# Weight loads of three chunks of 128 rows instead of four, from the output projection of a hybrid attention layer on

### What is the reference?

```python
D_MODEL, SEQ = 2048, 256
D_FF = -(-8 * D_MODEL // (3 * 256)) * 256          # 5632
xn = rmsnorm(x, attn_norm_g)
proj = xn @ w_in
...
y_mla = o_mla @ w_proj_mla
y_nsa = o_nsa @ w_proj_nsa
h = x + (sig(g_mla) * y_mla + sig(g_nsa) * y_nsa) @ w_out
hn = rmsnorm(h, ffn_norm_g)
out = h + (silu(hn @ w_ffn_gate) * (hn @ w_ffn_up)) @ w_ffn_down
```

### What does the change do?

Tiles from `w_out` on are cut into units of three chunks, and each unit is a load by itself (`alone`), so that it has 6 KB in each partition. A tile of 16 chunks becomes four units of three and one of four; a tile of 44 chunks becomes twelve of three and two of four. The last tile of `w_ffn_down` has 14 units of three and its two single chunks; before it had ten loads of four chunks, one of two, and the two singles. In all, 128 loads become 160.

```diff
+LATE_CHUNKS = 3
...
-        starts = list(range(0, chunks - singles, per_unit)) + list(range(chunks - singles, chunks)) + [chunks]
+        whole = chunks - singles
+        starts = list(range(0, whole, per_unit))
+        if per_unit == LATE_CHUNKS and chunks >= KD:
+            count, over = divmod(whole, per_unit)
+            sizes = [per_unit] * (count - over) + [per_unit + 1] * over
+            starts = [sum(sizes[:n]) for n in range(count)]
+        starts += list(range(whole, chunks)) + [chunks]
         self.units = [Step("unit", ("used",) if plain else ("hi", "lo", "used"), tile=self, chunk=c, m=c1 - c, first=c == 0, last=c1 == chunks, alone=c1 - c < per_unit)
                       for c, c1 in zip(starts, starts[1:])]
+        if per_unit == LATE_CHUNKS and chunks >= KD:
+            for u in self.units:
+                u.about["alone"] = True
...
-    wo = [post_tile(4, "m", [("w_out", n * N, N)], KD, 2) for n in range(NT)]
+    wo = [post_tile(4, "m", [("w_out", n * N, N)], KD, LATE_CHUNKS) for n in range(NT)]
...
-        gate = post_tile(4, "h", [("w_ffn_gate", n * N, N)], KD, 2)
-        up = post_tile(4, "h", [("w_ffn_up", n * N, N)], KD, 2)
+        gate = post_tile(4, "h", [("w_ffn_gate", n * N, N)], KD, LATE_CHUNKS)
+        up = post_tile(4, "h", [("w_ffn_up", n * N, N)], KD, LATE_CHUNKS)
...
-    down = [post_tile(4, "f", [("w_ffn_down", n * N, N)], KF, 2, singles=2 * ((n + 1) * N == OUT_COLS)) for n in range(OUT_COLS // N)]
+    down = [post_tile(4, "f", [("w_ffn_down", n * N, N)], KF, LATE_CHUNKS, singles=2 * ((n + 1) * N == OUT_COLS)) for n in range(OUT_COLS // N)]
```

### What did one profiled run look like?

The page is one execution under the profiler, slowest core; times in us unless marked ns, Lnnn a source line. Parts: engine busy times, 40 slices in busy tenths (PEclk is TensorE's granted clock), DMA queues, the critical chain, the costliest instruction groups (busy, mean ns, idle before and its releaser), DMA issues.

```text
span 969.6 us, 10748 instructions; the slowest of 8 cores (962.7 to 969.6 us)
## 1 busy us (share of the span) xinstructions
PE 816.7 (84%) x4186; PEld 432.8 (45%) x4186; DVE 272.4 (28%) x548; ACT 245.2 (25%) x531; POOL 98.6 (10%) x186
## 2 busy tenths in 40 slices
PE   8989999999999999999999998666665666666665
PEld 5656677766666467676455432211111111111111
DVE  5333534433233344654343221111111010111000
ACT  5513342334333343453233211100000000000000
POOL 2100001532000424333000000000000000000000
PEclk9999999999999999999999999999999999999999
DMA  9999999999999999989999999999999999999995
GB/s 259 284 309 336 322 314 308 294 339 339 328 338 331 330 334 336 319 283 328 331 340 338 328 338 339 339 332 330 342 340 333 329 342 339 334 330 344 341 338 201
DMA packets 49901, 314.07 MB, mean 324 GB/s; under 512 B 5695, under 2 KB 5951, under 8 KB 20987
## 3 DMA queue, kind: packets, MB, share of 16 engines
q1 hardware_dynamic: 49771, 312.87, 97.0%
q10 hardware_dynamic: 80, 0.52, 0.2%
HBM read 313.11 MB, written 0.26 MB: 323 GB/s over the span
## 4 chain that ended last, share of the span: by engine, by line
PE 53%; DMA 43%; DVE 1%; ACT 1%; issue 1%; SPq 1%; DVEq 0%; ACTq 0%
DMA more_raw<-w_half 31%; PE ps L1637 21%; DMA whi_raw<-w_half 9%; PE ps L1627 9%; PE ps L1629 8%; PE ps L1628 8%; PE ps L1755 3%; PE ps L1609 3%; DMA more_raw<-w_shared 2%; PE ps L1792 2%; DMA raw<-w_shared 1%; SPq L917 0%; PE ps L1632 0%; ACT whi L934 0%; DVEq L1176 0%
## 5 line engine op out<-in xcount | busy, mean ns | idle before, releaser
L1637 PE MATMUL ps<-more_raw,hS 128*64 128x512 f32 x416 | 101.6, 609 | 55.0 <-DMA more_raw<-w_half 55.0
L1627 PE MATMUL ps<-whi,xT_hi 128*128 128x384 f32 (+2 forms) x320 | 121.6, 380 | 8.0 <-DVE wlo L1180 5.2
L1629 PE MATMUL ps<-whi,xT_lo 128*128 128x384 f32 (+2 forms) x320 | 117.8, 368 | 0.0
L934 ACT ACTIVATE tmp<-ps 64x512 f32<-64x512 f32 (+2 forms) x71 | 33.3, 470 | 307.9 <-PE ps L1637 306.7
L1637 PEld LDWEIGHTS ps<-more_raw,hS 128*64 128x64 f32 x416 | 26.8, 137 | 124.5 <-DMA more_raw<-w_half 68.5
L1628 PE MATMUL ps<-wlo,xT_hi 128*128 128x384 f32 (+2 forms) x216 | 79.2, 366 | 0.0
L1627 PEld LDWEIGHTS ps<-whi,xT_hi 128*128 128x128 f32 x320 | 61.0, 190 | 39.6 <-issue 28.9
L1180 DVE TENSOR_TENSOR wlo<-raw,whi 128x768 fp32r<-128x768 f32 (+2 forms) x58 | 61.6, 1087 | 59.8 <-ACT whi L934 59.7
L1637 PE MATMUL ps<-raw,hS 128*64 128x512 f32 x192 | 47.3, 612 | 32.1 <-DMA raw<-w_half 30.7
L934 ACT ACTIVATE whi<-raw 128x768 fp32r<-128x768 f32 (+2 forms) x58 | 52.6, 940 | 47.1 <-DMA raw<-w_shared 46.8
L1637 PE MATMUL ps<-more_raw,xS 128*64 128x512 f32 (+2 forms) x296 | 64.2, 560 | 0.0
(11 more groups left out here) (269 smaller groups left out, 1069.6 us busy)
## 6 DMA issues: line engine op xcount, KB each, us to landing
more_raw<-w_half SPq DMA_DIRECT2D x76, 1024.0 KB, 33.9
more_raw<-w_shared SPq DMA_DIRECT2D x48, 1024.0 KB, 12.3
raw<-w_shared SPq DMA_DIRECT2D x41, 1024.0 KB, 11.8
raw<-w_half SPq DMA_DIRECT2D x33, 1024.0 KB, 34.1
raw<-w_shared SPq DMA_DIRECT2D x33, 768.0 KB, 10.5
more_raw<-w_shared SPq DMA_DIRECT2D x22, 768.0 KB, 10.2
whi_raw<-w_half SPq DMA_DIRECT2D x16, 1024.0 KB, 34.2
whi_raw<-w_shared SPq DMA_DIRECT2D x11, 1024.0 KB, 15.4
```

The source lines that it names most:

```text
L934: return nc.scalar.activation(dst, src, ACT.Copy, **kw)
L1627: nc.tensor.matmul(dst, x_hi, w_hi, start=first and not (shared and t), stop=False, skip_group_check=shared)
L1629: ins = nc.tensor.matmul(dst, x_lo, w_hi, start=False, stop=last, skip_group_check=shared)
L1637: ins = nc.tensor.matmul(dst, x, w_hi, start=c0 + c < 2, stop=c0 + c >= tile.chunks - 2, skip_group_check=True)
```

### What were the times without the change?

| | |
|---|---|
| median of 3 runs | 965.05 us (964.95 to 965.05) |
| the profiled execution, span | 969.6 us; its cores 962.7 to 969.6 us |
| TensorE (PE) busy | 84% of the span; in the last 40% of it about 60% to 70% |
| DMA queue of the weights | 97.0% of 16 engines' span, 312.87 MB |
| mean rate of DMA | 324 GB/s |
| loads of 1 MB from `w_half` | 125, 34 us from issue to landing (median) |
| smaller loads from `w_half` | one of 512 KB, two of 256 KB |

### Did it help?

New time over old: 1.0018, so close to no change.

The changed kernel took 967.56 us (median), the kernel before in the same runs 965.59 us. The ratio is 1.0018, with a 95% interval of 1.0011 to 1.0025: about 1.7 us slower.

The account below looks back on a forecast made before the run. The prediction took weight transfers to bound the kernel where the change acts. Terms between -1.4 us at the end and say +1.5 us for packets summed to nothing: 965.5 us, range 962.8 to 970.0 us.

Parts of the forecast that it names:

- -1.4 us at the end: Matmuls behind the last loads: five instead of eight, so up to 1.4 us of 3.70 us could go.
- +1.5 us for packets: Weight loads from the output projection on: about 25% more packets, a small cost of say +1.5 us.
- 8% more packets cost nothing there: 200 to 300 us against 700 to 800 us: 4980 packets moved 33.70 MB, 4612 moved 33.60 MB.
- costs nothing in the stretch itself: Late weights: TensorE waits slightly more, but has 18 us in 50 to spare; counted as nothing.
- The rival: Late weights: each packet costs time, 1.9% of 393 us, giving 972 us; half weight at most, slower overall 0.32.

### Why was the prediction right, and where its sum was not?

The prediction held in its result: 965.5 us in a range of 962.8 to 970.0 us, with "same" the likeliest, and 967.56 us with a ratio of 1.0018 measured. Its sum reached nothing by two terms that cancel (-1.4 us at the end, +1.5 us for packets); both were mis-sized, and the one for the end had the wrong sign. The +1.5 us was an allowance taken from no row. That the time came out in the range is in part luck: both costs are small.

**The main cause of the slowdown is a cost for each packet of the DMA engines, 8.7 ns here.** Each row of a load is one packet, and a packet of 4 bytes follows the rows of a load on each engine. Rows of 6 KB instead of 8 KB, for the same bytes, give each of the 16 DMA engines 256 more rows and 32 more packets of 4 bytes. With both kernels traced on one chip the weights from the output projection on, without their last 8 MB, took 366.62 us instead of 364.27 us: +2.35 us in the mean of eight cores, for 271 more packets on each engine, which is 8.7 ns each. With loads of 512 KB (253 instead of 128, rows of 4 KB, units of TensorE as before) this stretch took 373.56 us, 8.7 ns for each packet more as well, and the kernel 1.0089 times the time of the kernel before. A single pair of traces is a weak witness: in an earlier pair, not taken together, the same stretch was 368.2 us before and 367.8 us with the change, while the times without a trace gave 1.0018.

What the 8.7 ns are made of is not settled. In the traces the median packet of 2 KB took 84 ns, of 6 KB 234 ns and of 8 KB 309 ns, so 9 ns of a packet's duration belong to a packet of any length. But where one engine works alone without a gap, in the last microseconds, the next packet starts 3 to 4 ns before that duration is over: packets of 2, 4, 6 and 8 KB start every 80, 155, 231 and 306 ns, so only about 5 ns are fixed there. All loads have 8 rows for each engine, so a cost for each load instead of each row (78 ns in the stretch) would give the same times; that the mean row of 6 KB is longer than three quarters of one of 8 KB speaks for the rows. And it doesn't go on beyond 8 KB: with the units of three joined to loads of 1.5 MB, with rows of 12 KB, the stretch took 363.79 us, a gain of 1.8 ns for each packet saved.

The Trainium skill's page "DMA: Bandwidth & Descriptors", section "Why small descriptors are slow (HBM only)", names a fixed overhead of about 3 cycles for each packet on trn2; at the 850 MHz of its section "Where 436 GB/s comes from" that is an estimate of 3.5 ns. The kind of cost agrees with the traces; the size is about 5 ns in the gap-free packets and 8.7 ns in the busy stretch.

**The step that failed: "8% more packets cost nothing there".** The prediction compared two stretches of 100 us in one trace (337 GB/s with some rows of 6 KB, 336 GB/s with rows of 8 KB alone) and took equal rates for no cost. At 9 ns a packet the 331 more rows of that stretch are 0.19 us for each of 16 engines, 0.2% of 100 us, which is below one unit of the last digit of that rate. Scaled to the change (4096 more rows, 256 for each engine), the same 9 ns are 2.3 us. A comparison that can't see 0.3% can't rule out a cost that is to be known to 0.2% of the kernel. One trace against another doesn't settle it either: in the first pair of traces, from runs apart, the 100 us from 700 us on showed 336 GB/s before and 338 GB/s after, and in the pair from one chip 342 GB/s and 339 GB/s.

**That packets take longer than their median doesn't hide the cost.** A packet of 8 KB takes 309 ns in the median but 382.6 ns in the mean, so one could think that whatever makes the long ones (the memory, the other cores; not settled here) sets the rate and hides 9 ns. It doesn't: the mean for 6 KB was 289.0 ns and for 4 KB 196.0 ns, where three quarters and half of 382.6 ns with the part of the 9 ns that isn't saved give 289.2 ns and 195.8 ns. The extra time goes roughly with the bytes, and the cost for each packet comes on top. Roughly, as the rows of 8 KB left in the changed kernel took 387.7 ns and those of 12 KB 574.9 ns, both a little more than this rule gives.

**The end got longer, not shorter: +0.4 us instead of up to -1.4 us.** The prediction counted the chunks left for TensorE behind the last late load, five (3+1+1) instead of eight (4+2+1+1), priced them alike, and saved up to 1.4 us of 3.70 us. On one core of the first changed trace just that happened (start us, busy us, what, two records for a chunk; idle time before it in brackets):

```profile
954.04 2.79 PE L1647 MATMUL ps<-more_raw,fS 128*64 128x512 f32 x10 [0.20 <-DMA more_raw<-w_half]
```

The five chunks take 2.79 us, so 0.9 us is saved and not 1.4 us: three chunks take as long as four (below). And from the last weight landed to the end it was 5.73 us on that core too. What the prediction left out is the transfer that went with these matmuls. Before, the last row of the last load of four landed 2.87 us ahead of the last weight (on seven of eight cores), since 512 KB and two times 256 KB followed it. With the change the last row of the last load of three landed 1.62 us ahead, on every core: the load of two chunks, 1.25 us on a single engine, is gone, and TensorE had worked under it. 1.25 us less cover against 0.9 us less work is about +0.35 us (an estimate from these durations), of +0.39 us measured.

How many chunks wait behind the last late load differs (five to fourteen on the cores of the changed kernel), and the end doesn't depend on it (5.73 to 5.79 us). That number comes from the pace of the last loads. At the end one of the 16 DMA engines is behind the others and delivers its rows of the last loads alone. The last microseconds of the changed kernel, on its slowest core in the trace beside the kernel before (us, its length, busy time of PE, PEld, DVE, ACT and POOL, clock, DMA share, GB/s):

```profile
953.00:954.00 1.00, 1.00 (x5) 0.27 (x2) 0.00 (x0) 0.00 (x0) 0.00 (x0) 1.00 0.47 182
...
955.00:956.00 1.00, 1.00 (x6) 0.27 (x2) 0.00 (x0) 0.00 (x0) 0.00 (x0) 1.00 0.07 31
956.00:957.00 1.00, 1.00 (x4) 0.20 (x4) 0.00 (x0) 0.00 (x0) 0.00 (x0) 1.00 0.06 23
```

A share of 0.06 is one engine of 16. In the kernel before such an engine needs 8 rows of 309 ns, 2.47 us, for a load of four chunks, and TensorE, done with one in 1.94 us, waits for each of them (the idle time is in brackets at the end of a line: start us, busy us, what):

```profile
959.24 1.94 PE L1637 MATMUL ps<-more_raw,fS 128*64 128x512 f32 x8 [0.48 <-DMA more_raw<-w_half]
961.72 1.94 PE L1637 MATMUL ps<-more_raw,fS 128*64 128x512 f32 x8 [0.54 <-DMA more_raw<-w_half]
963.49 1.03 PE L1637 MATMUL ps<-whi_raw,fS 128*64 128x512 f32 x4
964.34 1.03 PE L1637 MATMUL ps<-more_raw,fS 128*64 128x512 f32 x4
```

In the changed kernel it needs 8 rows of 234 ns, 1.87 us, for a load of three, and TensorE 1.93 us, so where TensorE is behind it doesn't catch up, and the chain shows eleven chunks without a wait:

```profile
952.17 1.93 PE L1647 MATMUL ps<-raw,fS 128*64 128x512 f32 x6 [0.68 <-DMA raw<-w_half]
954.75 6.55 PE L1647 MATMUL ps<-more_raw,fS 128*64 128x512 f32 x22 [0.65 <-DMA more_raw<-w_half]
```

From the last weight landed to the end it was 5.37 us before and 5.76 us with the change. With loads of three in the last tile alone it was 5.74 us, and with only the last tile put back as it was before 5.38 us, so these 0.4 us come from the last tile.

**A unit of three chunks holds TensorE as long as one of four.** Three chunks (6 records) take 1.93 us, four (8 records) 1.94 us, two (4 records) 1.03 us. The code gives chunks in turn to rows 0 to 63 and 64 to 127 of the result, so four are two pairs and three leave one alone; that the pairing is the reason is read from the code and these three durations, and no run changed the order of the rows. By the Trainium skill's page "TensorEngine Tiling (Array Packing)", section "Key Properties", different tiles of the array can run matmuls in parallel, with which the 1.94 us for four agree. The prediction was right that this costs nothing in the stretch itself: TensorE's busy time rose from 31.65 to 39.40 of 50 us (850 to 900 us) and the DMA share stayed at 1.00. At the end it is why five chunks take 2.79 us.

**The rival was right in kind, too large in its size.** "A cost for each packet" was the strongest way to slower, priced at 1.9% of the 393 us of the late weights (a time of 972 us) in proportion to a stretch with rows of 4 KB and attention in it. The cost measured is 2.35 us, 0.6%. That stretch can have been slow by other things too, as its busy share of 0.99 suggests; no run took it apart.

Sum: +2.35 us and +0.39 us are 2.7 us. The ratios measured are 1.0018 (1.0011 to 1.0025) and, on the chip where the traces were compared, 1.0023 (1.0013 to 1.0034), 1.7 us and 2.2 us. The sum is inside the second interval and just above the first; the last 8 MB and the front part scatter by more than the rest.

### What carries over to other kernels?

Where the DMA engines have a share of 1.00, count packets for each engine, not only bytes: here each packet more cost 8.7 ns on the engine, so cutting rows from 8 KB to 6 KB cost 0.6% of the stretch and to 4 KB 2.6%, while rows of 12 KB gained 0.1%. Compare rates over the same work in traces of one chip and one run, and ask first whether the digits shown could show the effect that is to be excluded. At the end of a stream, size the last loads by what TensorE needs for one against what a single late DMA engine needs for its 8 rows: a load taken away takes its transfer time with it, which may have covered matmuls. Where two chunks run side by side, a unit with an even count of chunks is cheaper per chunk (1.94 us for four, 1.93 us for three).

### What did the runs show of the hardware?

- A packet took 9 ns and about 75 ns for each 2 KB in the median, alike for 2, 4 (159 ns), 6 and 8 KB; 12 KB took 460 ns. On an engine without gaps the next packet starts 3 to 4 ns before this duration is over (every 80 ns for 2 KB). The packet of 4 bytes that ends a load on each engine took 9 ns, and the next packet started 6 ns after it did. The Trainium skill's page "DMA: Bandwidth & Descriptors", section "Anatomy of one DMA — SWDGE (gpsimd) path", calls the write of the semaphore essentially free; here, on loads issued by the sync engine, it was those 6 ns on an engine, against 1.87 us for the rows of a load of three.
- The DMA engines of a core drift apart. In the first trace of the changed kernel, on its slowest core, five packets were under way 4 us before the last weight landed and one 2 us before. The last engine alone moved 23 to 31 GB/s, while all sixteen together had about 21 GB/s each.
- A queue of 28 us depth (changed; the median time from issue to landing), 34 us (before) or 19 us (loads of 512 KB) kept the share of the DMA engines at 1.00 alike.
